# Gated linear attention with its chunk loop written out: decays in one PSUM bank, two levels copied without masks, six modulation units earlier

### What is the reference?

```python
def _gla(q, k, v, logg, s0):
    ...
    def step(S, xs):
        qc, kc, vc, gc = xs
        b = jnp.cumsum(gc, axis=1)
        diff = b[:, :, None] - b[:, None, :]
        dec = jnp.exp(jnp.where(causal[None, :, :, None, None], diff, -jnp.inf))
        att = jnp.einsum('bihd,bjhd,bijhd->bhij', qc, kc, dec)
        o = jnp.einsum('bhij,bjhe->bihe', att, vc) + jnp.einsum('bihd,bhde->bihe', qc * jnp.exp(b), S)
        b_last = b[:, -1]
        S = S * jnp.exp(b_last)[..., None] + jnp.einsum('bjhd,bjhe->bhde', kc * jnp.exp(b_last[:, None] - b), vc)
        return S, o
...
    logg = (jax.nn.log_sigmoid((a @ w_gate + b_gate).astype(jnp.float32)) / GATE_TAU).reshape(B, L, H_C, DK_C)
```

### What does the change do?

- Keys and queries change places in `qk` (keys first), and the copy `kc` of the queries is gone.
- The exponential of a level goes to one PSUM bank, `decay`, used by all seven levels in turn, and VectorE multiplies from there.
- The products of the two coarsest levels are made only in the blocks that belong to the level, and ScalarE copies those blocks to `attT`; masked copies by VectorE remain for levels 2 to 7.
- The loop over chunks is written out, `v` has two buffers, the keys are transposed into the bank of `ps_d`.
- 16 modulation units in the GLA stage become 10; six stand in the gate stage, with four weight buffers.
- In the stage of the samples, ScalarE masks the transposed keys per sequence (`kdm`) in place of VectorE masking the values, ScalarE scales the states of heads 0 and 2, VectorE scales and adds in one instruction for heads 1 and 3, and the sums go in two halves of 4 sequences.

```diff
-def stage_gate(nc, g, w_a, w_gate, scan_mask, b):
+def stage_gate(nc, g, w_a, w_gate, scan_mask, b, spare, w_ada, ada_first, n_units):
...
+        BUFS = 4
+        ada = Modulation(nc, g, k, w_ada, ada_first, BUFS)
+        BETWEEN = (0, 1, 2, n_units)
...
+            for n in range(n_units):
+                if n >= BUFS:
+                    sp.wait_ge(ada.multiplied, n - BUFS + 1)
+                ada.load(sp, n, n % BUFS)
...
+            ada.start_tensor(pe)
+
+            def modulation(ns):
+                for n in ns:
+                    ada.multiply(pe, n, n % BUFS, 16 * (n // BUFS + 1))
+                    ada.turn(pe, n)
...
                 if h >= 2:
+                    modulation(range(BETWEEN[h - 2], BETWEEN[h - 1]))
                     pe.wait_ge(expd, 3 * (h - 2) + 1)
                 for n in range(NT):
                     last = nc.tensor.matmul(z[h % 2][:, n, 0:TT], wg[:, h * P:(h + 1) * P], aT[:, n * TT:(n + 1) * TT],
                                             start=True, stop=True)
                 last.then_inc(gated, 1)
+            modulation(range(BETWEEN[2], n_units))
...
+                for n in range(*((BETWEEN[h], BETWEEN[h + 1]) if h < 2 else (BETWEEN[2], BETWEEN[2] + 2) if h == 2
+                                 else (BETWEEN[2] + 2, n_units))):
+                    ada.take(act, n)
...
+                for n in range(*((BETWEEN[h], BETWEEN[h + 1]) if h < 2 else (BETWEEN[2], BETWEEN[2] + 2) if h == 2
+                                 else (BETWEEN[2] + 2, n_units))):
+                    ada.add(dve, n)
...
     NL = len(LEVELS)
+    NG = NL + 1
+    TOP = 2
+    NSEL = NG - TOP
...
         gram = [k.ps(f"gram{z}", [P, H, CH]) for z in range(2)]
-        ps_t = k.ps("ps_t", [P, H, CH])
+        decay = k.ps("decay", [P, H, CH])
         ps_o = k.ps("ps_o", [P, 2 * H, CH])
         ps_d = k.ps("ps_d", [P, H, DG])
-        ada, ada_dv = Modulation(nc, g, k, w_ada, 32, 2, True), k.sem("ada_dv")
...
+        ada, ada_dv = Modulation(nc, g, k, w_ada, ada_first, 2, True), k.sem("ada_dv")
+        ps_t = ps_d[:].rearrange("p h e -> p (h e)")[:, 0:H * CH].rearrange("p (h t) -> p h t", h=H)
...
+        def units(c):
+
+            return range(min(2 * (c - 1), n_units - NCH + c), min(2 * c, n_units - NCH + 1 + c)) if c else range(0)
...
+        def blocks(l):
+
+            s = LEVELS[l]
+            return [(slice(a, a + s), slice(a + s, a + 2 * s)) for a in range(0, CH, 2 * s)]
...
+            for c in range(NCH):
+                at_least(sp, deltaed, c - 1)
+                sp.dma_start(v[c % 2][:], v_dram[:, c * CH:(c + 1) * CH, :].rearrange(
+                    "h p e -> p h e")).then_inc(v_in[c % 2], 16)
+                if c == 1:
+                    for dst, src in ahead:
+                        sp.dma_start(dst, src).then_inc(ahead_in, 16)
+                for n in units(c):
+                    at_least(sp, ada.multiplied, n - 1)
+                    ada.load(sp, n, n % 2)
+            for n in range(units(NCH - 1)[-1] + 1, n_units):
...
+            def level_exp(c, l):
+                if c >= NCH:
+                    return
+                at = c * NL + l
+                act.wait_ge(subbed, c * (NL + 1) + l + 1)
+                at_least(act, scaled, at)
+                nc.scalar.activation(decay[:], E[l][:], ACT.Exp, scale=IT).then_inc(level_exped, 1)
+
+            def top_scores(c, l):
+
+                act.wait_ge(grammed, c * NG + l + 1)
+                if c == 0:
+                    act.wait_ge(zeroed, 1)
+                else:
+                    act.wait_ge(fixed, c)
+                for js, qs in blocks(l):
+                    last = nc.scalar.activation(attT[js, :, qs], gram[l % 2][js, :, qs], ACT.Copy)
+                last.then_inc(topped, 1)
+
...
+            ada.start_scalar(act)
+            for l in range(NL):
+                level_exp(0, l)
+            level_exp(1, 0)
+            for c in range(NCH):
+                top_scores(c, 0)
+                top_scores(c, 1)
+                level_exp(c + 1, 1)
+                if c:
+                    take_keys(c - 1)
+                for l in (2, 3, 4):
+                    level_exp(c + 1, l)
+                if c:
+                    take_outputs(c - 1)
+                key_exps(c)
+                level_exp(c + 1, 5)
+                query_exps(c)
+                level_exp(c + 1, 6)
+                for n in list(units(c))[:1]:
+                    ada.take(act, n)
+                last_exps(c)
+                level_exp(c + 2, 0)
+                for n in list(units(c))[1:]:
+                    ada.take(act, n)
                 fix_scores(c)
-            take(NCH - 2, 2 * NCH - 4)
-            state_exps(NCH - 1)
-            ada.take(act, 2 * NCH - 3)
-            fix_scores(NCH - 1)
-            take(NCH - 1, 2 * NCH - 2)
-            ada.take(act, 2 * NCH - 1)
+            take_keys(NCH - 1)
+            take_outputs(NCH - 1)
+            for n in range(units(NCH - 1)[-1] + 1, n_units):
...
+                    pe.wait_ge(scaled, c * NL + l + 1)
+                if l < TOP:
+                    at_least(pe, selected, c * NSEL + l - 1)
+                elif l < 2 * TOP:
+                    pe.wait_ge(topped, c * TOP + l - TOP + 1)
                 else:
-                    pe.wait_ge(kcopied, c + 1)
+                    pe.wait_ge(selected, c * NSEL + l - 2 * TOP + 1)
                 for h in range(H):
-                    rhs = X[l][:, h, :] if l < NL else chunk(qk, c)[:, h, :]
-                    last = nc.tensor.matmul(gram[l % 2][:, h, :], (X[l] if l < NL else kc)[:, h, :], rhs,
-                                            start=True, stop=True)
+                    keys, queries = (X[l][:, h, :], X[l][:, h, :]) if l < NL else (
+                        qk[:, h, c * CH:(c + 1) * CH], qk[:, H + h, c * CH:(c + 1) * CH])
+                    for js, qs in blocks(l) if l < TOP else [(slice(0, CH), slice(0, CH))]:
+                        last = nc.tensor.matmul(gram[l % 2][js, h, qs], keys[:, js], queries[:, qs],
+                                                start=True, stop=True)
...
+            for c in range(NCH):
                 scores(c, 0)
                 scores(c, 1)
-                turn_keys(c - 1)
-                ada.multiply(pe, c * 2 - 2, 0, c * 16)
+                if c:
+                    turn_keys(c - 1)
                 scores(c, 2)
-                outputs(c - 1, (0, 1))
+                if c:
+                    outputs(c - 1, (0, 1))
                 scores(c, 3)
-                outputs(c - 1, (2, 3))
-                ada.turn(pe, c * 2 - 2)
+                if c:
+                    outputs(c - 1, (2, 3))
                 scores(c, 4)
-                deltas(c - 1)
-                ada.multiply(pe, c * 2 - 1, 1, c * 16)
+                if c:
+                    deltas(c - 1)
+                ns = units(c)
+                if len(ns):
+                    multiply(ns[0])
                 scores(c, 5)
                 scores(c, 6)
-                ada.turn(pe, c * 2 - 1)
+                if len(ns):
+                    ada.turn(pe, ns[0])
+                if len(ns) > 1:
+                    multiply(ns[1])
                 scores(c, 7)
+                if len(ns) > 1:
+                    ada.turn(pe, ns[1])
             turn_keys(NCH - 1)
-            ada.multiply(pe, 2 * NCH - 2, 0, NCH * 16)
             outputs(NCH - 1, (0, 1, 2, 3))
             deltas(NCH - 1)
-            ada.turn(pe, 2 * NCH - 2)
-            ada.multiply(pe, 2 * NCH - 1, 1, NCH * 16)
-            ada.turn(pe, 2 * NCH - 1)
+            for n in range(units(NCH - 1)[-1] + 1, n_units):
+                multiply(n)
+                ada.turn(pe, n)
...
+                xh, dh, th = halves(X[l][:], s), halves(decay[:], s), halves(chunk(qk, c), s)
+                nc.vector.tensor_tensor(xh[:, :, :, 0, :], th[:, 0:H, :, 0, :], dh[:, :, :, 0, :], ALU.mult)
+                nc.vector.tensor_tensor(xh[:, :, :, 1, :], th[:, H:2 * H, :, 1, :], dh[:, :, :, 1, :],
...
+                dve.wait_ge(grammed, c * NG + l + 1)
+                if l == TOP:
+                    dve.wait_ge(topped, (c + 1) * TOP)
+                else:
+                    dve.wait_ge(selected, c * NSEL + l - TOP)
                 nc.vector.copy_predicated(attT[:], bc(lv[:, l, None, :], [P, H, CH]), gram[l % 2][:]).then_inc(selected, 1)
...
+            for c in range(NCH):
+                scale_level(c + 1, 0)
+                scale_level(c + 1, 1)
+                select(c, 2)
+                scale_level(c + 1, 2)
+                select(c, 3)
+                scale_level(c + 1, 3)
+                select(c, 4)
+                if c:
+                    state(c - 1)
+                scale_level(c + 1, 4)
+                select(c, 5)
+                scale_keys(c)
+                scale_level(c + 1, 5)
+                select(c, 6)
+                scale_queries(c)
+                scale_level(c + 1, 6)
```

(201 more changed lines are left out.)

131 lines of the change are left out of this document (39 added, 92 removed).

### What did one profiled run look like?

One profiled execution on the slowest core, in us unless ns is written; L12 is line 12 of the kernel. 1 busy time (PEld: TensorE's weight loads), 2 busy tenths in 40 slices (PEclk: granted clock), 3 DMA queues, 4 the chain that ended last, 5 costly groups with the idle time before them and its releaser, 6 DMA issues. The chain is left out here.

```text
span 3371.9 us, 51269 instructions
## 1 busy us (share of the span) xinstructions
PE 3014.2 (89%) x19508; PEld 2750.7 (82%) x19508; DVE 1543.6 (46%) x2318; ACT 1068.8 (32%) x1963; POOL 114.3 (3%) x133
## 2 busy tenths in 40 slices
PE   6999876886999999999998989587699999999997
PEld 5899853444989999999988988465499999999996
DVE  4243034564474444444564100785555444444546
ACT  4111112445453322333234111442444322333222
POOL 0000000000000000000000000451000000000000
PEclk9999977998999999999999999798799999999998
DMA  5342256872231111111123111232332111111113
GB/s 222 135 146 89 95 193 245 288 255 74 89 102 50 37 44 50 44 43 44 44 82 121 64 65 45 108 135 98 128 125 79 38 44 50 44 43 44 44 37 114
DMA packets 142142, 319.83 MB, mean 95 GB/s; under 512 B 12385, under 2 KB 75330, under 8 KB 133586
## 3 DMA queue, kind: packets, MB, share of 16 engines
q1 hardware_dynamic: 101330, 249.29, 21.3%
q10 hardware_dynamic: 40704, 69.09, 5.8%
HBM read 272.69 MB, written 45.64 MB: 94 GB/s over the span
## 5 line engine op out<-in xcount | busy, mean ns | idle before, releaser
L250 PE MATMUL f_acc<-h_hi,f_hi 128*128 128x352 f32 x1632 | 538.3, 330 | 11.8 <-issue 6.6
L250 PE MATMUL f_acc<-h_hi,f_lo 128*128 128x352 f32 x1632 | 532.4, 326 | 0.0
L250 PE MATMUL f_acc<-h_lo,f_hi 128*128 128x352 f32 x1632 | 529.5, 324 | 0.0
L250 PE MATMUL f_acc<-m_hi,f_hi 128*128 128x352 f32 x1248 | 412.5, 331 | 4.3 <-DVE m_lo L1556 3.3
L250 PE MATMUL f_acc<-m_hi,f_lo 128*128 128x352 f32 x1248 | 407.4, 326 | 0.0
L250 PE MATMUL f_acc<-m_lo,f_hi 128*128 128x352 f32 x1248 | 405.3, 325 | 0.0
L250 PE MATMUL f_acc<-f_ghi,f_hi 128*128 128x352 f32 x1056 | 345.6, 327 | 39.2 <-DVE y L1643 32.9
L250 PE MATMUL f_acc<-f_glo,f_hi 128*128 128x352 f32 x1056 | 340.9, 323 | 0.0
L250 PE MATMUL f_acc<-f_ghi,f_lo 128*128 128x352 f32 x1056 | 340.3, 322 | 0.0
L1643 DVE TENSOR_TENSOR y<-y,f_acc 128x1056 f32<-128x1056 f32 x160 | 198.7, 1252 | 297.9 <-PE f_acc L250 297.9
L250 PEld LDWEIGHTS f_acc<-h_hi,f_hi 128*128 128x128 f32 x1632 | 311.3, 191 | 14.8 <-issue 9.2
(11 more groups left out here) (362 smaller groups left out, 5052.6 us busy)
## 6 DMA issues: line engine op xcount, KB each, us to landing
f_st<-w_ffn SPq DMA_DIRECT2D x132, 512.0 KB, 3.5
kt<-cache_k SPq DMA_DIRECT2D x128, 256.0 KB, 5.1
att_vt<-cache_v SPq DMA_DIRECT2D x128, 256.0 KB, 5.7
gla_ada_w<-w_ada SPq DMA_DIRECT2D x16, 1024.0 KB, 5.7
x<-y ACTq DMA_DIRECT2D x9, 1408.0 KB, 5.5
ret_ada_w<-w_ada ACTq DMA_DIRECT2D x12, 1024.0 KB, 5.9
y<-w_qkv SPq DMA_DIRECT2D x10, 1024.0 KB, 6.1
open_ada_w<-w_ada SPq DMA_DIRECT2D x8, 1024.0 KB, 15.0
```

The lines of the kernel that those rows point to most:

```text
L250: last = nc.tensor.matmul(out, a(kk), b(kk), start=(n == 0), stop=(n == 3 * nk - 1))
```

### How long did it take before?

| | |
|---|---|
| median of 3 runs | 3374.9 us (3371.03 to 3378.8) |
| profiled execution | 3373.78 us, span 3371.9 us |
| TensorE matmul (PE) | 3014.2 us busy, 89% |
| TensorE weight load (PEld) | 2750.7 us busy, 82% |
| VectorE (DVE) | 1543.6 us busy, 46% |
| ScalarE (ACT) | 1068.8 us busy, 32% |
| GpSimd (POOL) | 114.3 us busy, 3% |
| gate stage | 2095.66 to 2137.5 us of the span |
| GLA stage, 8 chunks | 2137.5 to 2322.68 us |
| GLA stage of the samples | 2322.68 to 2376 us |

### Did it help?

About level: a run takes 0.48% less time than it did.

The changed kernel takes 3356.99 us (median of 4 runs, 3353.51 to 3362.51) against 3374.46 us before (4 runs, 3371.03 to 3378.8). The ratio is 0.9952, 95% interval 0.9937 to 0.9967: faster by about 17.5 us, or 0.5%, just under half of the 36 us forecast, and at the upper edge of the range.

What follows compares the result with a forecast made beforehand. The prediction took the GLA chunks as bound by TensorE and VectorE waiting for each other, with no engine full. It summed 16 + 4 + 5 + 14 - 3 = 36 us gained, giving 3339 us, range 3322 to 3357.

Steps and rivals of the forecast that it cites:

- That the kernel gets faster: Whole kernel: 3339 us predicted, with chance 0.95 of faster, 0.02 of the same and 0.03 of slower.
- 14 us in the stage of the samples: Samples' stage of 53.32 us: masking leaves VectorE and scaling is moved or fused, so VectorE and TensorE alternate; 14 us gained.
- still in the way: Samples' stage: the small output products remain an obstacle to VectorE and TensorE alternating in halves; no size of their own.
- 2.3 us for each of seven chunks, 16 us: GLA stage: each 20.25 us chunk gains 2.3 us net of new waits, 16 us over seven chunks.
- the ring of product, masked copy and next product: GLA chunks: no engine is full; TensorE and VectorE wait for each other, which bounds the 20.25 us chunk.
- the 0.5 assumed: GLA chunks: a scaling with one operand in PSUM takes about 0.5 us, against 0.69 on average before.
- 0.75 modulation units fewer per chunk: GLA chunks: TensorE loses on average 0.75 modulation units of 1.07 us, plus their transposes.
- The PSUM bank frees the scaling from GpSimd: GLA chunks: one operand in PSUM brings scalings near their 0.42 us with GpSimd idle, some 2 us over the chunk.
- The two masked copies, 1.45 us per chunk: GLA chunks: VectorE loses two masked copies of 0.725 us each, 1.45 us per chunk.
- 4 us in the prologue and first chunk: Start of the GLA stage: prologue and first chunk together gain 4 us.
- 5 us at the end of the GLA stage: End of the GLA stage, 14.68 us with two modulation units in it: about 5 us shorter.
- 3 us lost in the gate stage: Gate stage: six added units bring ScalarE copies, VectorE sums and waits for 1 MB loads; 3 us lost.

### Why was the prediction right in direction and wrong in size?

- **That the kernel gets faster: right.** It went from 3374.5 to 3357.0 us; the forecast was 3339 us. The gain lies in the GLA stage, 16.6 us shorter. Of that, 10.4 us came from six modulation units moved to the gate stage, which got 4.3 us longer. With the decays back in SBUF the GLA stage lost 7.5 us, with the two masked copies back 3.3. These three add up to more than 16.6, so they overlap, or the rest of the change costs something; that was not separated.
- **14 us in the stage of the samples: wrong, and the main cause of the miss.** The forecast took the 30.2 us of VectorE, mostly passes over the states, as what holds this stage, and gave the changed TensorE products no price and their clock no term. VectorE's work did fall from 30.2 to 14.5 us, but the stage took 53.8 us against 53.3. The change made the state products contract over the 32 rows of the tokens, where the kernel before had padded them with zeros to 128, and TensorE then ran at 0.50 of its clock, its lower level, for the rest of the stage: 20.8 us for the products of three heads. With the zeros alone put back, the same products took 13.7 us, the stage 44.4 us and the kernel 3350.0 us. With the small output products moved behind all state products, these still ran at 0.50 of the clock, so it was not the output products that held it down. The step that failed is the reading of the stage as VectorE's: its limit moved to TensorE, at half the clock. That accounts for 9.4 of the 14.6 us missed here. The small output products, which the forecast had named as still in the way, account for some more: moved to the end, they left a stage of 49.7 us in place of 53.8. Both edits were not run together.
- **2.3 us for each of seven chunks, 16 us: wrong.** The seven chunks went from 138.2 to 131.5 us, 6.7 us less. The forecast counted relief of VectorE, one engine of the ring of product, masked copy and next product, as a shorter ring. The relief came: scalings took 0.41 us, a little better than the 0.5 assumed, two masked copies were gone, VectorE was busy for 81.1 us in place of 105.7, and TensorE waited 1.6 us for masked copies in place of 16.3. But TensorE now waited 13.8 us, up to 2.3 us each time, for ScalarE to copy a modulation unit (4.8 before), since that copy stands in ScalarE's order behind exponentials that wait for the one bank, and 3.1 us for VectorE's sums of the units. All in all TensorE was idle for 3.1 us less and busy for 3.7 us less, which makes the 6.7 us; VectorE waited 35.5 us for products before its masked copies. With all units put back, the chunks took 140.1 us, longer than before the change. With the decays back in SBUF the waits for the copies were gone, but TensorE waited 24.3 us for VectorE and the chunks took 135.6 us.
- **The clock in these chunks, a term at nothing in the forecast.** It was 0.91 of full on average, from 1.00. As an estimate from these rows, at most some 12 us of the 131.5 are due to that (twice 9% of them at the lower level, and half of it lost). With whole products put back at the two coarsest levels the clock was 0.94 and the time as it was; with the decays in SBUF, and so without the waits for the copies, it was 0.90. Why it fell stays open, and so does how the missing 9 us divide between the waits and the clock.
- **0.75 modulation units fewer per chunk: miscounted.** Two of the six units that moved had stood at the end of the GLA stage, for which the forecast had a term of its own. The seven chunks went from 14 units to 10, 0.57 per chunk.
- **The PSUM bank frees the scaling from GpSimd: right.** With the decays in SBUF the scalings took 0.56 and 0.62 us on average and the GLA stage 7.5 us more. That agrees with the Trainium skill, "SBUF — State Buffer", section "SBUF: two separate sides": a VectorE instruction with two SBUF inputs and a GpSimd instruction that reads SBUF exclude each other. That one operand in PSUM keeps clear of it is what this run shows.
- **The two masked copies, 1.45 us per chunk: mis-sized.** Put back, with whole products, they cost the seven chunks 2.4 us, a quarter of their own 10 us, since VectorE had idle time for them.
- **4 us in the prologue and first chunk: too low.** They took 26.1 us in place of 32.4, 6.3 us less, and 25.4 with all units in the GLA stage.
- **5 us at the end of the GLA stage: too high.** 14.5 us became 11.0, 3.5 us less.
- **3 us lost in the gate stage: too low.** It lost 4.3 us, and with the units taken out again it took 41.9 us, as before.

The three stages together give 16.6 - 4.3 - 0.6 = 11.7 us of the 17.5. The traces show 1.5 us more behind these stages and 4.2 us ahead of them; whether the latter belong to the change stays open, as the traces of the edited kernels vary there by 13.8 us.

### What carries over to other kernels?

Before zero padding is removed from a matmul because the rows seem wasted, look at the granted clock of the stretch with and without it: here the state products averaged 0.79 of the clock with 128 rows and stayed at 0.50 with 32, and the 9.4 us that this cost took away all that the stage would have gained (8.8 us). Where two engines form a ring, price the ring and not the busier engine: much of the time taken from VectorE came back as waiting, while work taken out of the ring altogether (the modulation units) and the contention taken off the scalings did shorten the stage. When one buffer is shared by all steps of a queue, look at what stands behind it in that queue's order; an unrelated copy may be what the next engine waits for.

### What did the runs show of the hardware that was not expected?

- TensorE was busy without a break for 20.84 us in products of 32 rows, and its clock stayed at 0.50 throughout; with zeros in 96 more rows, the clock came back within the same products (0.79 on average over 13.71 us). The Trainium skill, "TensorE: Matmul & The Clock Gate", section "What's actually happening", has the clock follow how busy TensorE has been recently. By the busy time in this trace it should have come back here, and it did not; the measurement decides.
- A VectorE product of 128 x 256 elements took 0.41 us with one operand in PSUM while GpSimd was at work, and 0.56 to 0.62 us on average with both in SBUF. GpSimd gained as well: its subtractions of the same size took 0.61 and 0.70 us in the seven chunks, against 0.73 and 0.74 us with the decays in SBUF and 0.75 us before the change.
